# Two of the three products of a split-precision matmul as bf16, read with a step of two out of float32r tiles

## The chip, the cores and the metric

The kernel runs on the 8 cores of one Trainium2 chip (two dies: cores 0 to 3 and 4 to 7), each core with its own token slots and no traffic between cores. The time is the device time in microseconds of the slowest core. Matmuls run on TensorE, which also loads the stationary operand (the weights) of each; VectorE, ScalarE and GpSimd do the elementwise work, and the queue of SyncE fetches the weights.

## What is computed

One layer of a decoder: a half-step SwiGLU FFN, a mixer with three branches (dilated attention, causal pooling, attention into 256 memory tokens) and gates, a second FFN, and a last norm. Cut to what matters here:

```
def ffn_half(x, g, wg, wu, wd):
    h = rms_norm(x, g)
    return x + 0.5 * (silu(h @ wg) * (h @ wu)) @ wd

x = ffn_half(x, g_ffn1, w1_gate, w1_up, w1_down)          # 1024 -> 2816 -> 1024
u = rms_norm(x, g_mix);  p = u @ w_in                     # q, k, v, z, qm, gates
mem_k, mem_v = rms_norm(mem, g_mem) @ w_mem_kv
x = x + (sum_b sigmoid(gate_b) * (branch_b @ w_o_b)) @ w_out
x = ffn_half(x, g_ffn2, w2_gate, w2_up, w2_down)
y = rms_norm(x, g_final)
```

All tensors are float32.

## The kernel before, in words

Each core holds T = 704 token slots: 130 of its own (128 prompt tokens, one sample token, one spare) and the halo, older tokens whose keys, values and pooling inputs its own tokens need. The first FFN, the keys, the values and z are computed for all slots ("the halo's" matmuls), and so are the keys and values of the memory tokens. Queries, gates, the branches' output products, the output projection and the second FFN are for the 130 own columns only.

Weights come as a stream of 128 x 1024 float32 tiles (512 KB) through one DMA queue (SyncE) into a ring of four slots, with more slots in areas that come free later. ScalarE rounds each tile to float32r (`tile_high`, line 895), and VectorE, or GpSimd for some tiles (L1539), subtracts that from the raw tile (`tile_low`, line 1127). The place of the low part is chosen by `low_place`: for a tile of own columns (`for_own`) it is written as bf16, otherwise as float32r. Activations are split in the same way into `u[:, k, 0, :]` (high) and `u[:, k, 1, :]` (low), both float32r.

A product of two split operands takes three matmuls: high x high, low weight x high activation, high weight x low activation.

- `three` (L567, L568, L569) does so for the halo: three float32r matmuls into the same PSUM place. It is used by the first FFN (two loops: gate and up with 352 moving columns, down with 352), and by the jobs mem_k (256 columns), k (384, 386, 256, 258) and z (328).
- the jobs v and mem_v (L804, L805, L806) have the same three products with the activations as the stationary operand and 256 weight columns moving; in the v jobs of the sample token the stationary operand has two columns.
- `both` (L575, L577) is for own columns: the high weight in float32r times high and low activations side by side (260 columns), for every k block first, and then the low weight in bf16 times a bf16 copy of the activations (130 columns) for every block. A job has eight, four, two or one block.

TensorE runs them in a fixed order: first FFN gate/up (22 rounds of two tiles), down (22 tiles in two halves), then the list of jobs: mem_k, mem_v, k, q, v, z, qm, gate, pool, gate, branch, out, gate2/up2, down2, with the attention work between them. Before each tile it waits for that tile's low part (`ready`, L564). SyncE fetches a tile into a slot once TensorE has ended with the tile before it in that slot. The second FFN's and the output jobs' results are combined by VectorE, pair by pair (L1342).

Of the kernel before, what the change touches and what calls it, by code (L numbers as in the profile page):

```python
# [24 lines left out]
F32 = mybir.dt.float32  # L25
F32R = mybir.dt.float32r
BF16 = mybir.dt.bfloat16
ALU = mybir.AluOpType
# [3 lines left out]
P = 128  # L32
CORES = 8
D = 1024
KD = D // P
F = 2816
FT = F // P
# [10 lines left out]
GW = HG * DH  # L48
# [7 lines left out]
MEM = 256  # L56
# [12 lines left out]
HALF = T // 2  # L69
# [27 lines left out]
RING = 4  # L97
# [158 lines left out]
def for_own(t):  # L256

    return T_Q <= t < T_V or t >= T_QM
# [61 lines left out]
def decoder_step(nc, i, o):  # L320
    with ExitStack() as ctx:
# [46 lines left out]
        def area(at, *shape, dt=F32):  # L368
            n = int(np.prod(shape))
            ap = (hid if dt is F32 else hid_rounded)[:, at:at + n]  # L370
            names = "abc"[:len(shape)]
            if len(shape) == 1:
                return ap
            return ap.rearrange(f"p ({' '.join(names)}) -> p {' '.join(names)}", **dict(zip(names[1:], shape[1:])))
# [11 lines left out]

        mem = area(MEM_RAW, KD, MEM)
        mem_hl = area(MEM_HL, KD, 2, MEM, dt=F32R)
        mem_sq = u_flat[:, 0:KD * MEM].rearrange("p (k t) -> p k t", k=KD)
        gates_flat = gates[:, :, :].rearrange("p n t -> p (n t)")  # L390
        mem_rstd, mem_sum = gates_flat[:, 0:MEM], gates_flat[:, MEM:2 * MEM]
# [47 lines left out]

        x_slot = KD * T - 2 * TILE  # L440
        tile_raw = [w_raw[:, n, :] for n in range(RING)] + [x_flat[:, x_slot:x_slot + TILE]]
        tile_low = [w_low[:, n, :] for n in range(RING)] + [xr_flat[:, x_slot:x_slot + TILE]]
        tile_high = [w_high[:, n, :] for n in range(RING)] + [xr_flat[:, x_slot + TILE:x_slot + 2 * TILE]]
        hid_slots = (4 * TILE, 0, 2 * TILE, A_KT, A_V)
        for at in hid_slots:
            tile_raw.append(hid[:, at:at + TILE])
            tile_low.append(hid_rounded[:, at:at + TILE])
            tile_high.append(hid_rounded[:, at + TILE:at + 2 * TILE])
        tile_half = [w_low_half[:, n, 0:TILE] for n in range(RING)] + [xh_flat[:, 2 * x_slot:2 * x_slot + TILE]]
        tile_half += [hid_half[:, 2 * at:2 * at + TILE] for at in hid_slots]  # L450
        assert 6 * TILE <= ZONE and KD * NOWN * 3 <= 4 * TILE and 2 * LG_W + NPOOL * P <= x_slot


# [2 lines left out]
        for first in (KD, 0):  # L456
            of = slice(first, first + KD)
            tile_raw.append(u_rows[:, of, 0:P])
            tile_low.append(u_rounded_rows[:, of, 0:P])
            tile_high.append(u_rounded_rows[:, of, P:2 * P])  # L460
            tile_half.append(u_half_rows[:, of, 0:P])
        assert 2 * P <= Z0

        def low_place(t):
            return (tile_half if for_own(t) else tile_low)[SLOT[t]]

        def g_of(which, k):
            return gain[:, which * KD + k:which * KD + k + 1]
# [84 lines left out]
        def _(pe):  # L553
            def weight(t, b):
                n, at = SLOT[t], slice(b * P, (b + 1) * P)
                if n in U_SLOTS:
                    return tile_high[n][:, b, :], low_place(t)[:, b, :]
                return tile_high[n][:, at], low_place(t)[:, at]

            def ready(t):  # L560
                if on_pool(t):
# [1 line left out]
                else:  # L563
                    pe.wait_ge(w_split_low, t + 1 - sum(map(on_pool, range(t + 1))))  # L564

            def three(out, w, a_high, a_low, first, last):
                pe.matmul(out, w[0], a_high, start=first, stop=False)  # L567
                pe.matmul(out, w[1], a_high, start=False, stop=False)  # L568
                return pe.matmul(out, w[0], a_low, start=False, stop=last)  # L569

            def both(out, blocks, first, last):

# [25 lines left out]
            for f in range(FT):  # L598
                order = [(c, s) for c in range(2) for s in range(2)] if f == 0 else [(c, s) for s in range(2) for c in range(2)]
                if f >= 2:  # L600
                    pe.wait_ge(sem("gu_taken"), f - 1)
                if 2 <= f < 2 + len(BIAS_PARTS):
                    bias_rows(f - 2, 4 * (f % 2))
                for c, s in order:
                    ready(2 * f + s)
                    if f == 1 and (c, s) == (1, 0):
                        slot_stats(KD)
                    if f == 1 and (c, s) == (0, 1):
                        pe.wait_ge(sem("rooted"), 2)
                    for k in range(KD):  # L610
                        if f == 0 and s == 0:
                            pe.wait_ge(u_low, KD * c + k + 1)
                        cols = slice(c * HALF, (c + 1) * HALF)
                        last = three(ps[:, 4 * (f % 2) + 2 * s + c, 0:HALF], weight(2 * f + s, k), u[:, k, 0, cols],
                                     u[:, k, 1, cols], k == 0, k == KD - 1)
                    if c == 1:
                        last.then_inc((gate_done, up_done)[s], 1)


            for s in range(2):  # L620
                for f in range(FT):
                    e, t = s * FT + f, T_DOWN1 + (s * FT + f) // 2
                    ready(t)
                    pe.wait_ge(hs_low, e + 1)
                    for d in range(4):
                        if e == 0 and d % 2 == 0:
                            pe.wait_ge(hid_made, FT - 1 + d // 2)
                        for c in range(2):
                            b = 2 * d + c
                            if s and f == 0:  # L630
                                pe.wait_ge(x_added, b + 1)
                            cols = slice(c * HALF, (c + 1) * HALF)
                            last = three(ps[:, b, 0:HALF], weight(t, f % 2 * 4 + d), u[:, 4 + e % 4, 0, cols],
                                         u[:, 4 + e % 4, 1, cols], f == 0, f == FT - 1)
                            if f == FT - 1 and b < 7:
                                last.then_inc(down_done, 1)
                    if f % 2:
                        last.then_inc(w_used, 1)
# [136 lines left out]
            for j, job in enumerate(JOBS):  # L775
# [9 lines left out]
                if job.kind == "mem_k":  # L785
                    if j == 0:
                        pe.wait_ge(sem("mem_low"), 1)
                    for k in range(KD):
                        last = three(ps[:, bank, 0:MEM], weight(job.tiles[0], k), mem_hl[:, k, 0, :], mem_hl[:, k, 1, :],
                                     k == 0, k == KD - 1)  # L790
                elif job.kind in ("mem_v", "v"):
                    for k in range(KD):
                        n = SLOT[job.tiles[k // 4]]
                        w_h, w_l = (w[n][:, k % 4 * GW:(k % 4 + 1) * GW] for w in (tile_high, tile_low))
                        if job.kind == "mem_v":
                            cols, act, n = slice(at[1] * P, (at[1] + 1) * P), mem_hl, P
                        else:
                            g, b = at
                            sample = b == KEYS[g] // P
                            first = SLOT_S if sample else KEY0[g] + b * P  # L800
                            n = 2 if sample else P
                            cols, act = slice(first, first + n), u
                        out = ps[0:n, bank, 0:GW]
                        pe.matmul(out, act[:, k, 0, cols], w_h, start=k == 0, stop=False)  # L804
                        pe.matmul(out, act[:, k, 0, cols], w_l, start=False, stop=False)  # L805
                        last = pe.matmul(out, act[:, k, 1, cols], w_h, start=False, stop=k == KD - 1)  # L806
                elif job.kind in ("k", "z"):
                    if job.kind == "k":
                        g, c, first, n = at
# [3 lines left out]
                    for k in range(KD):  # L813
                        if j == FIRST["k"]:
                            pe.wait_ge(u_low, 2 * KD + k + 1)
                        last = three(ps[:, bank, 0:n], weight(job.tiles[0], k), u[:, k, 0, first:first + n],
                                     u[:, k, 1, first:first + n], k == 0, k == KD - 1)
                elif job.kind in ("q", "qm", "gate", "gate2", "up2"):
                    if j == FIRST["q"]:
                        pe.wait_ge(sem("u_half"), 1)  # L820
# [300 lines left out]
        def _(dve):  # L1121
            order = Order(dve, sem("dve_order"))

            def split_one(t):
                if not on_pool(t):
                    dve.wait_ge(w_split_high, t + 1)
                    dve.tensor_tensor(low_place(t), tile_raw[SLOT[t]], tile_high[SLOT[t]].bitcast(F32), ALU.subtract  # L1127
                                      ).then_inc(w_split_low, 1)

            splits = Splits(split_one)  # L1130
# [369 lines left out]
        def _(gp):  # L1500
# [35 lines left out]
            def split_one(t):  # L1536
                if on_pool(t):
                    gp.wait_ge(w_split_high, t + 1)
                    gp.tensor_tensor(low_place(t), tile_raw[SLOT[t]], tile_high[SLOT[t]].bitcast(F32), ALU.subtract  # L1539
                                     ).then_inc(w_pool_low, 1)  # L1540


# [280 lines left out]
```

## Time and profile before

| | us |
|---|---|
| runs shown (three) | 992.34, 1005.71, 1008.75 |
| median | 1005.71 |
| profiled execution, span of its slowest core (core 6) | 1005.7 |
| the same, fastest core (core 0) | 980.7 |
| TensorE matmuls busy, core 6 | 908.5 (6240) |
| VectorE, ScalarE, GpSimd busy, core 6 | 550.7, 353.2, 236.5 |

How to read it: one execution is recorded on all cores, and the page shows the slowest. A matmul's record overlaps the next one's, because the array is a pipeline and the end is modelled, so busy times of TensorE are no measure of its pace; the distance between two starts is. The granted clock is given as a share of 2.4 GHz, the full level. Some per cent of the matmul records can be missing.

### The profile page before, as it was taken

How to read it: one execution, taken by the hardware profiler on the slowest of the kernel's cores; microseconds unless marked ns; L12 is line 12 of the kernel's file. 1: busy time of each engine (PE TensorE's matmuls, PEld its weight loads, DVE VectorE, ACT ScalarE, POOL GpSimd, SP SyncE). 2: the span in 40 equal slices, each digit the busy share in tenths (PEclk: the TensorE clock that was granted, in tenths of full speed). 3: DMA queues.
4: the chain of work that ended last, by engine and by line, in shares of the span. 5: the costliest groups of instructions: out<-in, count | busy, mean ns of one | idle time of the engine just before them, and what ended most of it. 6: DMA issues, size and time to landing. Idle time of an engine off the chain costs nothing. (4 is left out here: it accounts for less than half of the span.)

```text
span 1005.7 us, 14532 instructions; the slowest of 8 cores (980.7 to 1005.7 us)
## 1 busy us (share of the span) xinstructions
PE 908.5 (90%) x6240; PEld 869.8 (86%) x6240; DVE 550.7 (55%) x722; ACT 353.2 (35%) x497; POOL 236.5 (24%) x163
## 2 busy tenths in 40 slices
PE   5899999999999999999999899999997566877676
PEld 5799999999999999999999898888887456776576
DVE  4532232323333334335447764438577897899975
ACT  6311212121221213333443532216455525655552
POOL 1400000000000000000100400324674943566653
PEclk9988888899999999999999899999897768999988
DMA  7111121111221222112322545687764646688860
GB/s 214 63 64 43 63 64 63 63 63 63 76 72 63 65 83 64 63 63 66 124 64 63 152 131 164 188 257 197 224 210 131 205 126 203 205 261 225 236 209 25
DMA packets 54384, 125.15 MB, mean 124 GB/s; under 512 B 4331, under 2 KB 28027, under 8 KB 54031
## 3 DMA queue, kind: packets, MB, share of 16 engines
q1 hardware_dynamic: 51376, 113.03, 36.5%
q0 software_dynamic: 2944, 11.19, 4.0%
q8 instruction: 50, 0.82, 0.3%
q14 instruction: 14, 0.11, 0.0%
HBM read 119.29 MB, written 4.91 MB: 123 GB/s over the span
## 5 line engine op out<-in xcount | busy, mean ns | idle before, releaser
L567 PE MATMUL ps<-u,w_high 128*128 128x352 f32 (+3 forms) x1112 | 369.2, 332 | 12.0 <-DVE w_low L1127 10.1
L569 PE MATMUL ps<-u,w_high 128*128 128x352 f32 (+3 forms) x1112 | 367.4, 330 | 0.0
L568 PE MATMUL ps<-u,w_low 128*128 128x352 f32 (+3 forms) x1112 | 366.7, 330 | 0.0
L567 PEld LDWEIGHTS ps<-u,w_high 128*128 128x128 f32 x1112 | 218.4, 196 | 14.8 <-issue 13.6
L568 PEld LDWEIGHTS ps<-u,w_low 128*128 128x128 f32 x1112 | 219.5, 197 | 0.2 <-issue 0.2
L569 PEld LDWEIGHTS ps<-u,w_high 128*128 128x128 f32 x1112 | 218.5, 196 | 0.0
L895 ACT ACTIVATE w_high<-w_low_full 128x1024 fp32r<-128x1024 f32 x142 | 148.5, 1052 | 119.6 <-DMA w_low_full<-in_w_stream 119.4
L1127 DVE TENSOR_TENSOR w_low<-w_low_full,w_high 128x1024 fp32r<-128x1024 f32 x85 | 109.5, 1290 | 86.5 <-ACT w_high L895 86.5
L930 ACT ACTIVATE act_tmp<-act_tmp 128x704 f32<-128x704 f32 x22 | 17.4, 792 | 265.5 <-DVE act_tmp L1174 265.5
L1526 POOL DMA_DIRECT2D hid_full<-in_mem x1 | 0.6, 557 | 348.4 <-DVE u L1163 348.4
L1174 DVE TENSOR_TENSOR act_tmp<-ps,rstd 128x704 f32<-128x704 f32 x22 | 19.6, 892 | 103.5 <-PE ps L569 103.5
L575 PE MATMUL ps<-u,w_high 128*128 128x260 f32 x328 | 53.8, 310 | 19.3 <-DVE u L1327 7.6
L1539 POOL TENSOR_TENSOR w_low_half<-w_low_full,w_high 128x1024 bf16<-128x1024 f32 x22 | 59.4, 2709 | 41.4 <-ACT w_high L895 41.4
L575 PEld LDWEIGHTS ps<-u,w_high 128*128 128x128 f32 x328 | 45.5, 203 | 25.5 <-issue 11.7
L1163 DVE TENSOR_TENSOR u<-hid_full,u 128x704 fp32r<-128x704 f32 x44 | 37.4, 889 | 50.3 <-ACT u L942 50.3
L942 ACT ACTIVATE u<-hid_full 128x704 fp32r<-128x704 f32 x44 | 32.4, 784 | 71.7 <-PE ps L569 71.7
L1127 DVE TENSOR_TENSOR w_low_half<-w_low_full,w_high 128x1024 bf16<-128x1024 f32 x35 | 48.8, 1397 | 10.7 <-ACT w_high L895 10.7
L1180 DVE TENSOR_TENSOR hid_full<-ps,rstd 128x704 f32<-128x704 f32 x22 | 19.5, 886 | 59.3 <-PE ps L569 59.3
L1539 POOL TENSOR_TENSOR hid_half<-hid_full,hid 128x1024 bf16<-128x1024 f32 x17 | 44.3, 2609 | 30.8 <-ACT hid L895 30.8
L1342 DVE TENSOR_REDUCE act_tmp<-ps 128x130 f32<-128x260 f32 x84 | 35.3, 420 | 15.7 <-PE ps L577 15.7
L1539 POOL TENSOR_TENSOR u_half<-u_full,u 128x1024 bf16<-128x1024 f32 x13 | 33.5, 2578 | 29.7 <-ACT u L895 29.7
L1458 DVE TENSOR_TENSOR hid_full<-act_tmp 128x130 f32<-128x130 f32 x22 | 35.9, 1631 | 2.1 <-ACT act_tmp L1110 1.0
(292 smaller groups left out, 1308.7 us busy)
## 6 DMA issues: line engine op xcount, KB each, us to landing
w_low_full<-in_w_stream SPq DMA_DIRECT2D x142, 512.0 KB, 3.9
hid_full<-in_w_stream SPq DMA_DIRECT2D x28, 512.0 KB, 4.7
u_full<-in_w_stream SPq DMA_DIRECT2D x21, 512.0 KB, 5.7
x_full<-in_w_stream SPq DMA_DIRECT2D x18, 512.0 KB, 5.1
x_full<-in_x SPq DMA_DIRECT2D x8, 352.0 KB, 10.9
out_k<-hid_full POOLq DMA_DIRECT2D x1, 1284.0 KB, 11.2
hid_full<-in_mem POOLq DMA_DIRECT2D x1, 1024.0 KB, 5.1
x_full<-bias_rows POOLq DMA_DIRECT2D x4, 256.0 KB, 6.3
```

The costliest lines, as they stand in the source:

```text
L567: pe.matmul(out, w[0], a_high, start=first, stop=False)
L568: pe.matmul(out, w[1], a_high, start=False, stop=False)
L569: return pe.matmul(out, w[0], a_low, start=False, stop=last)
L575: pe.matmul(out, w[0], a_pair, start=first and n == 0, stop=False, skip_group_check=True)
L895: act.activation(tile_high[SLOT[t]], tile_raw[SLOT[t]], ACT.Copy).then_inc(w_split_high, 1)
L942: act.activation(u[:, 4 + e % 4, 0, :], hid_f[:, f, :], ACT.Copy).then_inc(hs_high, 1)
L1127: dve.tensor_tensor(low_place(t), tile_raw[SLOT[t]], tile_high[SLOT[t]].bitcast(F32), ALU.subtract).then_inc(w_split_low, 1)
L1163: dve.tensor_tensor(u[:, 4 + e % 4, 1, :], hid_f[:, e % FT, :], u[:, 4 + e % 4, 0, :].bitcast(F32), ALU.subtract).then_inc(hs_low, 1)
L1174: dve.tensor_tensor(act_tmp[:, f % 2, :].rearrange("p (c t) -> p c t", c=2), ps[:, b:b + 2, 0:HALF], by_half, ALU.mult).then_inc(sem("gate ...
L1342: return dve.tensor_reduce(to, halves, AX_X, ALU.add)
L1458: dve.tensor_tensor(h2[:, f % H2_RING, :], pair[:, f % 2, :], pair[:, 2 + f % 2, :], ALU.mult).then_inc(sem("h2_made"), 1)
L1539: gp.tensor_tensor(low_place(t), tile_raw[SLOT[t]], tile_high[SLOT[t]].bitcast(F32), ALU.subtract).then_inc(w_pool_low, 1)
```

## The change

The second and third product of `three`, and of the v and mem_v jobs, take bf16 operands. The low part of every weight tile is now written as bf16 (`low_place` is gone, `tile_low` is what `tile_half` was). The high parts are not copied: the upper two bytes of a float32r element are read in place as bf16, through a view with a step of two (`top`, `u16`, `mem_hl16`, `tile_high16`). The low activations stay float32r in memory and are read the same way. The first product is unchanged.

```diff
+        mem_hl16 = mem_hl.bitcast(BF16)[:, :, :, 1::2]
+        u16 = u[:, :, :, :].bitcast(BF16)[:, :, :, 1::2]
...
-        tile_low = [w_low[:, n, :] for n in range(RING)] + [xr_flat[:, x_slot:x_slot + TILE]]
...
+        def top(rounded):
+
+            return rounded.bitcast(BF16)[:, 1::2]
+
+        tile_low = [w_low_half[:, n, 0:TILE] for n in range(RING)] + [xh_flat[:, 2 * x_slot:2 * x_slot + TILE]]
+        tile_high16 = [top(tile_high[n]) for n in range(RING + 1)]
...
-        def low_place(t):
-            return (tile_half if for_own(t) else tile_low)[SLOT[t]]
...
-            def three(out, w, a_high, a_low, first, last):
-                pe.matmul(out, w[0], a_high, start=first, stop=False)
-                pe.matmul(out, w[1], a_high, start=False, stop=False)
-                return pe.matmul(out, w[0], a_low, start=False, stop=last)
+            def three(out, w, act, act16, k, cols, first, last):
+                pe.matmul(out, w[0], act[:, k, 0, cols], start=first, stop=False)
+                pe.matmul(out, w[1], act16[:, k, 0, cols], start=False, stop=False)
+                return pe.matmul(out, w[2], act16[:, k, 1, cols], start=False, stop=last)
...
                         pe.matmul(out, act[:, k, 0, cols], w_h, start=k == 0, stop=False)
-                        pe.matmul(out, act[:, k, 0, cols], w_l, start=False, stop=False)
-                        last = pe.matmul(out, act[:, k, 1, cols], w_h, start=False, stop=k == KD - 1)
+                        pe.matmul(out, act16[:, k, 0, cols], w_l, start=False, stop=False)
+                        last = pe.matmul(out, act16[:, k, 1, cols], w_16, start=False, stop=k == KD - 1)
...
-                    dve.tensor_tensor(low_place(t), tile_raw[SLOT[t]], tile_high[SLOT[t]].bitcast(F32), ALU.subtract
+                    dve.tensor_tensor(tile_low[SLOT[t]], tile_raw[SLOT[t]], tile_high[SLOT[t]].bitcast(F32), ALU.subtract
                                       ).then_inc(w_split_low, 1)
```

The callers of `three` pass the pair of views and the block instead of two slices, `weight` returns the stepped view as a third part, and GpSimd's split gets the same edit as VectorE's.

## Rows read from the trace of the kernel before

**Rows 1.** The cores: span of each and mean granted clock.

```profile
core 0: 980.7 us, clock 0.958
core 6: 1005.7 us, clock 0.921
```

**Rows 2.** Windows, core 6: busy time by engine with instructions, clock, DMA share, GB/s.

```profile
core 6: us, PE busy (x) PEld busy (x) DVE busy (x) ACT busy (x) POOL busy (x), PEclk, DMA share, GB/s
60.00:200.00 140.00, 140.00 (x781) 137.51 (x780) 43.65 (x58) 22.41 (x24) 0.52 (x1) 0.81 0.18 61
220.00:360.00 140.00, 140.00 (x882) 140.00 (x881) 46.22 (x46) 25.71 (x28) 0.00 (x0) 1.00 0.21 69
...
860.00:1005.00 145.00, 107.65 (x1001) 96.85 (x998) 123.79 (x168) 74.52 (x132) 80.81 (x30) 0.95 0.67 196
```

**Rows 3.** The same window on core 0.

```profile
60.00:200.00 140.00, 140.00 (x885) 137.90 (x884) 48.13 (x63) 25.22 (x27) 0.52 (x1) 1.00 0.21 69
```

**Rows 4.** Timeline of TensorE (start, duration, instruction), full clock, 352 columns: first and last of 18.

```profile
319.70 0.32 PE L567 MATMUL ps<-u,w_high 128*128 128x352 f32 x1
...
322.41 0.32 PE L569 MATMUL ps<-u,w_high 128*128 128x352 f32 x1
```

**Rows 5.** Timeline, clock 0.5, 256 columns: first and last of 16.

```profile
568.03 0.41 PE L567 MATMUL ps<-hid,w_high 128*128 128x256 f32 x1
...
571.23 0.41 PE L567 MATMUL ps<-hid,w_high 128*128 128x256 f32 x1
```

**Rows 6.** Timeline, v jobs: 24 with two-column weights, then full ones (seven).

```profile
640.50 0.28 PE L804 MATMUL ps<-w_high,u 128*2 128x256 f32 x1
...
643.23 0.28 PE L804 MATMUL ps<-w_high,u 128*128 128x256 f32 x1
...
643.95 0.28 PE L804 MATMUL ps<-w_high,u 128*128 128x256 f32 x1
```

**Rows 7.** Timeline, full clock, a q job of eight blocks and the next's start.

```profile
618.62 1.22 PE L575 MATMUL ps<-u,w_high 128*128 128x260 f32 x8
619.68 0.64 PE L577 MATMUL ps<-ssum_half,w_low_half 128*128 128x130 bf16 x8
620.13 1.22 PE L575 MATMUL ps<-u,w_high 128*128 128x260 f32 x8
```

**Rows 8.** Timeline, full clock, starts of two branch jobs of four blocks.

```profile
819.66 0.73 PE L575 MATMUL ps<-x,w_high 128*128 128x260 f32 x4
...
820.44 0.73 PE L575 MATMUL ps<-x,w_high 128*128 128x260 f32 x4
```

**Rows 9.** Timeline, full clock, pool jobs of one block: first and third bf16 matmul.

```profile
754.04 0.23 PE L577 MATMUL ps<-x_half,w_low_half 128*128 128x130 bf16 x1
...
754.53 0.23 PE L577 MATMUL ps<-x_half,w_low_half 128*128 128x130 bf16 x1
```

**Rows 10.** Line 654, norm statistics: duration min/median/max, first and last start.

```profile
L654 PE MATMUL ps<-mean,ssum x22: 164/251/251, 576.3 to 578.5; 128*128 128x2 f32 x20, 128*2 128x2 f32 x2
```

**Rows 11.** Timeline, clock 0.5, branch jobs of two blocks and of four.

```profile
810.16 0.78 PE L575 MATMUL ps<-x,u 128*128 128x260 f32 x2
...
810.94 0.78 PE L575 MATMUL ps<-x,u 128*128 128x260 f32 x2
...
814.99 1.22 PE L575 MATMUL ps<-x,hid 128*128 128x260 f32 x4
...
816.41 1.21 PE L575 MATMUL ps<-x,u 128*128 128x260 f32 x4
```

**Rows 12.** Groups by line and shape, whole span: busy and mean ns, idle before.

```profile
L568 PEld LDWEIGHTS ps<-u,w_low 128*128 128x128 f32 x1112 | 219.5, 197 | 0.2 <-issue 0.2
L1127 DVE TENSOR_TENSOR w_low<-w_low_full,w_high 128x1024 fp32r<-128x1024 f32 x85 | 109.5, 1290 | 86.5 <-ACT w_high L895 86.5
L1127 DVE TENSOR_TENSOR w_low_half<-w_low_full,w_high 128x1024 bf16<-128x1024 f32 x35 | 48.8, 1397 | 10.7 <-ACT w_high L895 10.7
L577 PEld LDWEIGHTS ps<-ssum_half,w_low_half 128*128 128x128 bf16 x328 | 20.5, 103 | 2.2
```

More of the change, by code:

```diff
@@ L446, in decoder_step @@
             tile_raw.append(hid[:, at:at + TILE])
-            tile_low.append(hid_rounded[:, at:at + TILE])
+            tile_low.append(hid_half[:, 2 * at:2 * at + TILE])
             tile_high.append(hid_rounded[:, at + TILE:at + 2 * TILE])
-        tile_half = [w_low_half[:, n, 0:TILE] for n in range(RING)] + [xh_flat[:, 2 * x_slot:2 * x_slot + TILE]]
-        tile_half += [hid_half[:, 2 * at:2 * at + TILE] for at in hid_slots]
+            tile_high16.append(top(tile_high[-1]))
         assert 6 * TILE <= ZONE and KD * NOWN * 3 <= 4 * TILE and 2 * LG_W + NPOOL * P <= x_slot
@@ L458, in decoder_step @@
             tile_raw.append(u_rows[:, of, 0:P])
-            tile_low.append(u_rounded_rows[:, of, 0:P])
+            tile_low.append(u_half_rows[:, of, 0:P])
             tile_high.append(u_rounded_rows[:, of, P:2 * P])
-            tile_half.append(u_half_rows[:, of, 0:P])
+            tile_high16.append(tile_high[-1].bitcast(BF16)[:, :, 1::2])
         assert 2 * P <= Z0
-        def low_place(t):
-            return (tile_half if for_own(t) else tile_low)[SLOT[t]]
         def g_of(which, k):
@@ L556, in weight @@
                 if n in U_SLOTS:
-                    return tile_high[n][:, b, :], low_place(t)[:, b, :]
-                return tile_high[n][:, at], low_place(t)[:, at]
+                    return tile_high[n][:, b, :], tile_low[n][:, b, :], tile_high16[n][:, b, :]
+                return tile_high[n][:, at], tile_low[n][:, at], tile_high16[n][:, at]
             def ready(t):
@@ L613, in _ @@
                         cols = slice(c * HALF, (c + 1) * HALF)
-                        last = three(ps[:, 4 * (f % 2) + 2 * s + c, 0:HALF], weight(2 * f + s, k), u[:, k, 0, cols],
-                                     u[:, k, 1, cols], k == 0, k == KD - 1)
+                        last = three(ps[:, 4 * (f % 2) + 2 * s + c, 0:HALF], weight(2 * f + s, k), u, u16, k, cols, k == 0,
+                                     k == KD - 1)
                     if c == 1:
@@ L632, in _ @@
                             cols = slice(c * HALF, (c + 1) * HALF)
-                            last = three(ps[:, b, 0:HALF], weight(t, f % 2 * 4 + d), u[:, 4 + e % 4, 0, cols],
-                                         u[:, 4 + e % 4, 1, cols], f == 0, f == FT - 1)
+                            last = three(ps[:, b, 0:HALF], weight(t, f % 2 * 4 + d), u, u16, 4 + e % 4, cols, f == 0,
+                                         f == FT - 1)
                             if f == FT - 1 and b < 7:
@@ L788, in _ @@
                     for k in range(KD):
-                        last = three(ps[:, bank, 0:MEM], weight(job.tiles[0], k), mem_hl[:, k, 0, :], mem_hl[:, k, 1, :],
-                                     k == 0, k == KD - 1)
+                        last = three(ps[:, bank, 0:MEM], weight(job.tiles[0], k), mem_hl, mem_hl16, k, slice(0, MEM), k == 0,
+                                     k == KD - 1)
                 elif job.kind in ("mem_v", "v"):
@@ L793, in _ @@
                         n = SLOT[job.tiles[k // 4]]
-                        w_h, w_l = (w[n][:, k % 4 * GW:(k % 4 + 1) * GW] for w in (tile_high, tile_low))
+                        w_h, w_l, w_16 = (w[n][:, k % 4 * GW:(k % 4 + 1) * GW] for w in (tile_high, tile_low, tile_high16))
                         if job.kind == "mem_v":
-                            cols, act, n = slice(at[1] * P, (at[1] + 1) * P), mem_hl, P
+                            cols, act, act16, n = slice(at[1] * P, (at[1] + 1) * P), mem_hl, mem_hl16, P
                         else:
@@ L801, in _ @@
                             n = 2 if sample else P
-                            cols, act = slice(first, first + n), u
+                            cols, act, act16 = slice(first, first + n), u, u16
                         out = ps[0:n, bank, 0:GW]
                         pe.matmul(out, act[:, k, 0, cols], w_h, start=k == 0, stop=False)
-                        pe.matmul(out, act[:, k, 0, cols], w_l, start=False, stop=False)
-                        last = pe.matmul(out, act[:, k, 1, cols], w_h, start=False, stop=k == KD - 1)
+                        pe.matmul(out, act16[:, k, 0, cols], w_l, start=False, stop=False)
+                        last = pe.matmul(out, act16[:, k, 1, cols], w_16, start=False, stop=k == KD - 1)
                 elif job.kind in ("k", "z"):
@@ L815, in _ @@
                             pe.wait_ge(u_low, 2 * KD + k + 1)
-                        last = three(ps[:, bank, 0:n], weight(job.tiles[0], k), u[:, k, 0, first:first + n],
-                                     u[:, k, 1, first:first + n], k == 0, k == KD - 1)
+                        last = three(ps[:, bank, 0:n], weight(job.tiles[0], k), u, u16, k, slice(first, first + n), k == 0,
+                                     k == KD - 1)
                 elif job.kind in ("q", "qm", "gate", "gate2", "up2"):
@@ L1538, in split_one @@
                     gp.wait_ge(w_split_high, t + 1)
-                    gp.tensor_tensor(low_place(t), tile_raw[SLOT[t]], tile_high[SLOT[t]].bitcast(F32), ALU.subtract
+                    gp.tensor_tensor(tile_low[SLOT[t]], tile_raw[SLOT[t]], tile_high[SLOT[t]].bitcast(F32), ALU.subtract
                                      ).then_inc(w_pool_low, 1)
```

## The prediction

> **What bounds the kernel now.** I read the spans and granted clocks of the cores first. Core 6, the slowest, took 1005.7 us at a mean clock of 0.921, core 0 took 980.7 us at 0.958 [rows 1]. The windows say where the slow die lost it: between 60 and 200 us core 6 is granted 0.81 of full clock and issues 781 matmuls, core 0 in the same stretch 1.00 and 885 [rows 2, 3]. Next, what sets the pace. In both windows of the first FFN TensorE is busy for all 140 us while VectorE and ScalarE are busy for a third of it or less, so to about 564 us the time is the number of matmuls times their spacing. Later it isn't: in the last 145 us TensorE is busy 108 us and VectorE 124 [rows 2]. A busy time of a matmul says little, since the records overlap (330 ns each, one every 160); the spacing of starts is what counts, so all prices below are spacings from the timeline.
>
> The spacing is not set by columns alone. At the 1.2 GHz level 256 columns take (571.23 - 568.03)/15 = 213.3 ns, exactly one column a cycle [rows 5]. At the 2.4 GHz level that would be 106.7 ns, and 352 columns 146.7 ns. Measured at full clock: 352 columns (322.41 - 319.70)/17 = 159.4 ns [rows 4], 256 columns 0.72/6 = 120 ns, and 256 columns behind weights only two columns wide 2.73/24 = 113.8 ns [rows 6]. So a float32r matmul carries an overhead of about 13 ns whatever its width, about 7 ns where the next weight load is tiny, and none that can be seen once the clock is lower: at 0.81 the spacing is 140/781 = 179 ns, and 352 columns at 0.81 of 2.4 GHz are 181 ns. One group of three on one k block costs 3 x 159.4 = 478 ns at full clock, and 3 x 179.3 = 538 ns at 0.81.
>
> **What the change touches.** First FFN: 44 gate and up tiles x 16 groups, 22 down tiles x 16 groups = 1056 groups of three. mem_k 32, mem_v 32, k 64, v 104, z 32: 264 more. So 1320 groups, 3960 of the kernel's 6240 matmuls. In each the first product stays float32r, and the second and third, with their weight loads, become bf16, read with a step of two out of 4-byte elements. The number of matmuls, loads, columns and DMAs stays. All a group can save is overhead: 478 - 3 x 146.7 = 38 ns.
>
> **The price of a bf16 product next to a float32r one.** The kernel's own-token jobs already do this with 260 float32r and 130 bf16 columns. A dense job of eight and eight takes 620.13 - 618.62 = 1.51 us [rows 7], one of four and four 820.44 - 819.66 = 0.78 us [rows 8]. The difference divided by four is 182.5 ns for one more float32r and one more bf16 product; 390 columns are 162.5 ns, so the two overheads sum to 20 ns, and with 13 for float32r, 7 are left for bf16. In the job of four there remain 780 - 4 x 182.5 = 50 ns, once a job. That is a price for going from float32r to bf16 and back, or the first float32r load showing behind a 54 ns bf16 matmul. How long such a load is: the statistics matmuls, with two columns behind full-width 4-byte weights, start every (578.5 - 576.3)/21 = 105 ns [rows 10]. So 51 ns stick out, which is all of the 50. Here every bf16 matmul has 256 columns or more (107 ns), so nothing sticks out. Alternation one by one is harder: the pool jobs take (754.53 - 754.04)/2 = 245 ns [rows 9], 62 over 182.5, less 51 for the load: 11 ns for the two switches. At the 1.2 GHz level two and two take 810.94 - 810.16 = 0.78 us; 780 columns are 650, the load is twice as long and sticks out 210 - 108 = 102, so 28 ns for the switches [rows 11]. Four and four take 1.42 [rows 11], 1300 of it columns: 18 ns.
>
> **The sum for a group at full clock.** Columns 440. Bf16 overhead 2 x 7 = 14. Float32r overhead between 7 (tiny load behind it) and 13 (four-byte load behind it); behind it now stands a bf16 load, whose record is 103 ns against 197 [rows 12], so I take 10. Switches between 0 (job of four) and 11 (pool jobs): 6. Sum 470 against 478: 8 ns gained. Bounds: 440 + 7 = 447 with bf16 overhead and switches at nothing (31 gained); 440 + 3 x 13 + 11 = 490 where a stepped read costs the overhead of a float32r read (12 lost), since it walks over the same bytes. No row shows a stepped bf16 read; I exclude half rate because float32r reads four bytes a column at full rate already.
>
> At 0.81 the columns hide every overhead, so nothing is gained, and the switches lie between the 11 of full clock and the 28 of half clock, or nothing. I take 12 lost; bounds 0 and 28.
>
> **The sum for the profiled execution.** The stretch at 0.81 is about 160 us long (its window and the clock around it), 160/0.538 = 297 groups. The other 1023 run at full clock: 1023 x 8 = 8.2 us gained, 297 x 12 = 3.6 lost, together 4.6 us: 1005.7 - 4.6 = 1001.1. I say 1001.
>
> **What hides the rest.** VectorE now writes the low weight halves of the 90 halo tiles as bf16: 1397 ns instead of 1290 by the means of the two forms [rows 12], 90 x 107 ns = 10 us. In the FFN it lies under TensorE (VectorE 44 us busy of 140, [rows 2]); a tile lasts 16 x 478 ns = 7.6 us and the split is a fifth of it. If the cover were gone it would cost up to 0.1 us for a tile. ScalarE, the DMAs and their slots are unchanged: a tile comes free when its last matmul ends, so an earlier end pulls the next fetch with it. What is gained before 564 us moves everything behind it. Of the 264 groups after it some gain may be lost to waits for tiles; at 8 ns each they are worth 2 us.
>
> A page speaks of the loads: by the Trainium skill, "TensorE: Matmul & The Clock Gate", section on weight-path perf modes, a 128-wide non-fp32 weight load goes faster over four ports, strided or packed. The two records above agree for packed ones. It would change nothing here, as a load of either kind lies under a 147 ns matmul.
>
> **Rivals.**
> 1. *Forecast: overheads shrink and switches take most of it back.* 1001, its own range 986 to 1022. For it: rows 7 to 9 price both in this very kernel.
> 2. *The overhead goes wholly.* A group at 447: 1023 x 31 = 32 us, with nothing lost at 0.81, gives 974. For it: 7 ns behind the tiny weights shows that part of the overhead belongs to the load. Against: the bf16 jobs still show 7.
> 3. *The clock cap goes.* All of die 1 is at 0.81 for 160 us here, core 0 is not; if that follows from what the array draws, narrower operands may lift it. The 297 groups would take 470 instead of 538: 20 us, and with the 8.2 it gives 977. Against: a third of the matmuls stay float32r, and nothing in the trace ties the cap to the type. The Trainium skill, same page, the part on the clock gate, calls 13/16 of the clock a current limit of a whole die that depends on the data; the 0.81 of one die alone agrees, and by that rule this rival could come true.
> 4. *Slower: a switch costs more between wide matmuls, or a stepped read does.* In each group the array goes to bf16 and back. If the whole 62 ns of the pool jobs were switches and no load, a group would be 440 + 13 + 14 + 62 = 529: 1023 x 51 = 52 us, and by the same reading of half clock (130 ns over two and two) some 95 ns at 0.81, 28 us: 1086. It decides from about 498 ns a group, 20 us in 1023. At the stepped-read bound of 490 it is 1005.7 + 12.3 + 297 x 28 ns = 1026. Against: the 105 ns load accounts for all of the 50. The Trainium skill, "SBUF — State Buffer", the note on cachelines, holds that bf16 can be stepped by up to eight elements without loss; by that the stepped read is free, and no row here shows it.
> 5. *Nothing changes in the engine*: the forms of the second and third product would stay 4-byte. It would give 1006 and lies inside the forecast.
>
> **Numbers.** Forecast with 5: 0.66. Rival 2: 0.09. Rival 3: 0.11. Rival 4: 0.14. About 2% is what a measurement of this kernel can tell from no change; 2 and 3 are beyond it on the fast side, 4 on the slow one: faster 0.20, same 0.66, slower 0.14. The range reaches from rivals 2 and 3 (974, 977) to the stepped-read bound: 973 to 1024. The runs shown have the median 1005.71, equal to the profiled span, and a lowest of 992.34, near what core 6 would take without the cap (1005.7 - 297 x 60 ns = 988). Without it the same sum gives 988 - 1320 x 8 ns = 977.
>
> **What would show it.** In the first FFN at full clock: starts of the three products 470 ns apart in sum, the bf16 ones some 154 each, so 893 matmuls instead of 882 in a window of 140 us. Where the stretch is at 0.81: 179 to 184 each. L568 and L569 as bf16 with loads of some 100 ns. L1127 near 1.3 to 1.4 us, with no wait of TensorE on it that wasn't there. I am wrong if the group lies under 455 or above 490, or if the halo's savings vanish in waits on tiles.

## The result, and the profile after

The changed kernel is slower by about one per cent: the ratio to the kernel before is 1.0124 (95% interval 1.0107 to 1.014), where the forecast was a small gain. The medians of all 22 runs go the other way, 1004.5 us against 1009.0; they can't be compared, because 16 of the runs of before took 1005 us and more, like the profiled one, whose die 1 was granted 0.81 of the clock for a while [rows 2], and only five of the changed kernel's were slow (1022 us and more), so the ratio is taken over the others (medians of 991 us before and 1004 us after).

Two cores of the changed kernel and its fastest: span and mean granted clock. Both dies run at the same clock (0.954 in the median of each), and every core takes longer than core 0 did before [rows 1]:

```profile
core 1: 999.8 us, clock 0.950
...
core 5: 1000.4 us, clock 0.953
core 6: 991.4 us, clock 0.958
```

The windows of its slowest core (5), columns as in [rows 2]. TensorE is still busy throughout, VectorE still a third of the time, but at full clock TensorE issues 866 and 862 matmuls in 140 us, where 885 [rows 3] and 882 [rows 2] were issued before. Loads of weights are down from 140 us to 86:

```profile
60.00:200.00 140.00, 140.00 (x866) 86.33 (x865) 46.69 (x62) 25.18 (x27) 0.52 (x1) 1.00 0.22 65
220.00:360.00 140.00, 140.00 (x862) 86.92 (x861) 45.33 (x45) 25.18 (x27) 0.00 (x0) 1.00 0.22 68
```

The groups by line and shape: the two correction products and their loads are bf16, these loads take half as long as before (96 and 101 ns against 197), and VectorE's split, now all bf16, takes 1293 ns on average [rows 12]:

```profile
L571 PE MATMUL ps<-u,w_high 128*128 128x352 f32 x1056 | 479.7, 454 | 12.8 <-DVE w_low_half L1131 10.5 <-issue 1.9 <-DVE u L1139 0.4
L572 PE MATMUL ps<-u,w_low_half 128*128 128x352 bf16 x1056 | 350.1, 332 | 0.0
L573 PE MATMUL ps<-u,w_high 128*128 128x352 bf16 x1056 | 336.9, 319 | 0.0
L571 PEld LDWEIGHTS ps<-u,w_high 128*128 128x128 f32 x1112 | 210.7, 189 | 81.3 <-issue 13.8 <-DVE u L1139 1.3 <-DVE w_low_half L1131 1.1
L1131 DVE TENSOR_TENSOR w_low_half<-w_low_full,w_high 128x1024 bf16<-128x1024 f32 x120 | 155.0, 1293 | 95.1 <-ACT w_high L899 94.8
L573 PEld LDWEIGHTS ps<-u,w_high 128*128 128x128 bf16 x1112 | 112.4, 101 | 0.0
L572 PEld LDWEIGHTS ps<-u,w_low_half 128*128 128x128 bf16 x1112 | 107.3, 96 | 140.2 <-issue 7.3
```

The timeline of TensorE on core 5 at full clock. From the first to the last line shown are 25 groups, (332.08 - 319.86)/25 = 489 ns each; before it was 478 [rows 4]. A count in a window gives up to 4 ns less (3 x 140 us / 862 is 487, over 866 it is 485; before, 882 and 885 give 476 and 475). The record of a float32r matmul now begins under the bf16 one ahead of it, so the three starts are no equal steps, and only the group as a whole can be read:

```profile
319.83 0.32 PE L573 MATMUL ps<-u,w_high 128*128 128x352 bf16 x1
319.86 0.45 PE L571 MATMUL ps<-u,w_high 128*128 128x352 f32 x1
320.15 0.33 PE L572 MATMUL ps<-u,w_low_half 128*128 128x352 bf16 x1
320.32 0.32 PE L573 MATMUL ps<-u,w_high 128*128 128x352 bf16 x1
...
332.08 0.45 PE L571 MATMUL ps<-u,w_high 128*128 128x352 f32 x1
```

These are groups of the gate and up part. In the down part a group takes 485 ns (core 1, 25 groups from 449.65 to 461.77 us) against 476 before (from 449.92 to 461.83).

The weight loads of the first stretch show where a change of type bites. The float32r load (L571, 319.84) starts with the bf16 matmul before its own (L573, 319.83), and the second bf16 load (L573, 320.16) with the matmul of L572: each is a matmul ahead. The first bf16 load (L572) starts at 320.15, together with its own matmul: behind a float32r matmul the bf16 load was not taken ahead. The groups above show the same over the whole run: 140.2 us of idle time before the 1112 loads of L572, none before those of L573.

```profile
319.84 0.19 PEld L571 LDWEIGHTS ps<-u,w_high 128*128 128x128 f32 x1
320.15 0.10 PEld L572 LDWEIGHTS ps<-u,w_low_half 128*128 128x128 bf16 x1
320.16 0.10 PEld L573 LDWEIGHTS ps<-u,w_high 128*128 128x128 bf16 x1
```

Where the time came from, on core 1, which has full clock in the first FFN in both profiles. Before, its first q job, a sample v job's start and end, and its first z job start at:

```profile
598.42 1.14 PE L575 MATMUL ps<-u,w_high 128*128 128x260 f32 x8
...
632.88 0.28 PE L804 MATMUL ps<-w_high,u 128*2 128x256 f32 x1
...
635.60 0.28 PE L804 MATMUL ps<-w_high,u 128*128 128x256 f32 x1
...
649.84 0.32 PE L567 MATMUL ps<-u,w_high 128*128 128x328 f32 x1
```

and after:

```profile
607.43 1.22 PE L579 MATMUL ps<-u,w_high 128*128 128x260 f32 x8
...
641.75 0.36 PE L808 MATMUL ps<-w_high,u 128*2 128x256 f32 x1
...
646.00 0.38 PE L808 MATMUL ps<-w_high,u 128*128 128x256 f32 x1
...
661.58 0.42 PE L571 MATMUL ps<-u,w_high 128*128 128x328 f32 x1
```

The first q job comes 9.0 us later. The slower groups of the first FFN would give 704 x 11 + 352 x 9 ns = 10.9 us; two waits near its start, for a tile's low part and for GpSimd, are together 1.7 us shorter than before. Between q and z 2.7 us more are lost (54.15 us instead of 51.42). There are three sample v jobs there, with weights two columns wide, and the one shown takes 4.25 us instead of 2.72. The two differences are the whole of it: this core took 988.2 us before and 999.8 after, and from z to the end 338.4 and 338.2.

### The profile page after: what moved, and what is told of

The parts are those of the page before. It is cut to its first block and busy times, and to the rows that moved or that the text cites. A ratio compares the mean times of both kernels' runs of the same rounds, so it can differ in the third digit from the quotient of the medians.

```text
span 1000.4 us, 14532 instructions; the slowest of 8 cores (991.4 to 1000.4 us)
## 1 busy us (share of the span) xinstructions
PE 901.7 (90%) x6240; PEld 637.5 (64%) x6240; DVE 547.9 (55%) x722; ACT 352.2 (35%) x497; POOL 236.9 (24%) x163
## 5 line engine op out<-in xcount | busy, mean ns | idle before, releaser
L571 PE MATMUL ps<-u,w_high 128*128 128x352 f32 (+3 forms) x1112 | 504.0, 453 | 12.8 <-DVE w_low_half L1131 10.5
L572 PE MATMUL ps<-u,w_low_half 128*128 128x352 bf16 (+3 forms) x1112 | 368.0, 331 | 0.0
L573 PE MATMUL ps<-u,w_high 128*128 128x352 bf16 (+3 forms) x1112 | 354.2, 319 | 0.0
L571 PEld LDWEIGHTS ps<-u,w_high 128*128 128x128 f32 x1112 | 210.7, 189 | 81.3 <-issue 13.8
L1131 DVE TENSOR_TENSOR w_low_half<-w_low_full,w_high 128x1024 bf16<-128x1024 f32 x120 | 155.0, 1293 | 95.1 <-ACT w_high L899 94.8
L572 PEld LDWEIGHTS ps<-u,w_low_half 128*128 128x128 bf16 x1112 | 107.3, 96 | 140.2 <-issue 7.3
L573 PEld LDWEIGHTS ps<-u,w_high 128*128 128x128 bf16 x1112 | 112.4, 101 | 0.0
L579 PEld LDWEIGHTS ps<-u,w_high 128*128 128x128 f32 x328 | 45.8, 204 | 25.1 <-issue 12.1
L899 ACT ACTIVATE hid<-hid_full 128x1024 fp32r<-128x1024 f32 x28 | 29.1, 1045 | 18.6 <-DMA hid_full<-in_w_stream 18.6
```

The lines of the kernel that those rows point to most:

```text
L571: pe.matmul(out, w[0], act[:, k, 0, cols], start=first, stop=False)
L572: pe.matmul(out, w[1], act16[:, k, 0, cols], start=False, stop=False)
L573: return pe.matmul(out, w[2], act16[:, k, 1, cols], start=False, stop=last)
L579: pe.matmul(out, w[0], a_pair, start=first and n == 0, stop=False, skip_group_check=True)
L899: act.activation(tile_high[SLOT[t]], tile_raw[SLOT[t]], ACT.Copy).then_inc(w_split_high, 1)
L1131: dve.tensor_tensor(tile_low[SLOT[t]], tile_raw[SLOT[t]], tile_high[SLOT[t]].bitcast(F32), ALU.subtract).then_inc(w_split_low, 1)
```

## Experiments

Theory B is that the type changes in each group cost the time, theory A that it is the stepped read. The expectations give each its condition. All group times are of the gate and up part of the first FFN at full clock, from the timeline as the distance of equal lines; a count is that of matmuls in the window 60 to 200 us. Where a product takes the wrong operand or loses its lower bits, only the time is of use.

**Moving columns packed.** Low activations are written as bf16 in a row, and both corrections move them. The second product so takes the low instead of the high activations.

```diff
+        u_low16 = u_all_half[:, :, 1, 0:T]
...
+            def ffn_three(out, w, k, cols, first, last):
+                pe.matmul(out, w[0], u[:, k, 0, cols], start=first, stop=False)
+                pe.matmul(out, w[1], u_low16[:, k, cols], start=False, stop=False)
+                return pe.matmul(out, w[2], u_low16[:, k, cols], start=False, stop=last)
```

> In the first FFN the second and third product move packed bf16 columns (step one) instead of stepped ones; both read the low activations, so the second product is of the wrong operand and only the time counts. Weights as in the changed kernel. After the change a group of three takes 489 ns at full clock against 478 before. Theory A (a stepped read of the moving columns costs the overhead of a float32r read, 13 ns or more instead of 5 to 7): the group falls by 12 to 20 ns to 469 to 477, the run to some 985. Theory B (the overhead comes from going to bf16 and back in each group): the group stays at 485 to 491, the run near 1002.

Measured: 994.2 us in one run, beside 993.8 for the kernel before (median of 13). Timeline of core 0, two starts of the first product 25 groups apart, 11.89 us, so 476 ns a group:

```profile
319.76 0.44 PE L577 MATMUL ps<-u,w_high 128*128 128x352 f32 x1
...
331.65 0.45 PE L577 MATMUL ps<-u,w_high 128*128 128x352 f32 x1
```

The two stepped reads of the moving columns so cost 13 ns a group, some 6 a product. The group is where theory A put it (469 to 477); the run, expected at some 985, is not. Theory B as the whole cause (485 to 491) falls. But all changes of type are still there, in a group that is hardly shorter than the 478 of before: what they cost is left to the next runs.

**Stationary columns packed.** The third product takes the packed low weights (in place of the high ones).

```diff
+            def packed_weight(t, b):
+                w = weight(t, b)
+                return w[0], w[1], w[1]
```

> In the first FFN the third product takes its weights from the packed low tile instead of the stepped high tile (wrong operand, only the time counts); moving columns stay stepped. Theory A and B both: no change, 487 to 491 ns a group. A third theory C (a stepped weight load disturbs the stream): the group falls by 5 ns or more.

Measured: 1004.1 us in one run, 868 matmuls in the window against 866, and 12.19 us over 25 groups against 12.22. A stepped weight load is free or nearly so: theory C falls. The loads' records agree: 101 ns for the third product's stepped load in the groups above, 100 packed here. By the Trainium skill, "TensorE: Matmul & The Clock Gate", section on weight-path perf modes, the fast load is to be had strided or packed, and these two records bear it out.

```profile
60.00:200.00 140.00, 140.00 (x868) 86.33 (x867) 47.16 (x62) 25.19 (x27) 0.52 (x1) 1.00 0.21 65
```

**By type.** Eight float32r products first, then their sixteen bf16 ones.

```diff
+                for out, w, k, cols, first, last in products:
+                    pe.matmul(out, w[0], u[:, k, 0, cols], start=first, stop=False, skip_group_check=True)
+                done = []
+                for out, w, k, cols, first, last in products:
+                    pe.matmul(out, w[1], u16[:, k, 0, cols], start=False, stop=False, skip_group_check=True)
+                    done.append(pe.matmul(out, w[2], u16[:, k, 1, cols], start=False, stop=last, skip_group_check=True))
```

> In the first FFN the eight float32r products of a tile's part are issued first and the sixteen bf16 ones behind them, so the type changes twice for 24 matmuls instead of twice for three. Operands as in the changed kernel, stepped. Theory B (switches cost 20 to 25 ns a group): the group falls to 467 to 470 ns and the run to some 980, faster than before the change. Theory A (stepped reads): the group falls by at most the 11 ns of two switches that the pool jobs gave, to 478 to 489.

Measured: 993.7 us, ratio to before 0.9993 (0.9976 to 1.0009). Timeline of core 7: from one block's first product to the next block's is 3.78 us, 472 ns a group (other blocks there take up to 3.83), with the same stepped operands that took 489. Theory B's group came within 2 to 5 ns, and theory A's 478 to 489 falls:

```profile
320.98 1.57 PE L577 MATMUL ps<-u,w_high 128*128 128x352 f32 x8
322.39 0.33 PE L580 MATMUL ps<-u,w_low_half 128*128 128x352 bf16 x1
322.56 0.32 PE L581 MATMUL ps<-u,w_high 128*128 128x352 bf16 x1
322.71 0.32 PE L580 MATMUL ps<-u,w_low_half 128*128 128x352 bf16 x1
...
324.76 0.45 PE L577 MATMUL ps<-u,w_high 128*128 128x352 f32 x1
```

The first bf16 matmul behind the float32r ones takes 0.17 us, the others 0.155: the price is paid once a block. The time fell only to that of before, not to theory B's 980, though a group is 6 ns under before's. On core 1 the first FFN starts at 16.48 us, where the changed kernel started at 10.52, since the first tile now waits for all eight activation blocks; and at the start of each half of the down part stand waits of 2.76 and 1.55 us, where the changed kernel had one of 1.91:

```profile
16.48 2.69 PE L577 MATMUL ps<-u,w_high 128*128 128x352 f32 x8 [16.48 <-DVE u L1152]
...
362.24 1.53 PE L577 MATMUL ps<-u,w_high 128*128 128x352 f32 x8 [2.76 <-DVE hid_full L1203]
...
448.92 1.54 PE L577 MATMUL ps<-u,w_high 128*128 128x352 f32 x8 [1.55 <-DVE x_full L1213]
```

From the first q to the first z job, where the halo's jobs still alternate, it takes 55.4 us on that core, against 51.42 before.

**Second product only.** The third stays in float32r.

```diff
-                return pe.matmul(out, w[2], act16[:, k, 1, cols], start=False, stop=last)
+                return pe.matmul(out, w[0], act[:, k, 1, cols], start=False, stop=last)
```

> The halo's three-term matmuls keep the third product in float32r; only the second is bf16 with stepped moving columns (the v and mem_v jobs as in the changed kernel). Theory B: the two switches stay, and the group stays near 489 ns. Theory A: one stepped read instead of two; with 13 ns for a float32r product and about 16 for a stepped one, 482 to 486 ns.

Measured: 1011.3 us in one run. Timeline of core 0, 25 groups in 12.25 us, 490 ns each: theory B's 489, and not A's 482 to 486. One bf16 product between two of float32r costs about as much as two: undoing half the change gives nothing back. In the down part a group even takes 497 ns, against 485 in the changed kernel; why is open.

```profile
319.75 0.32 PE L571 MATMUL ps<-u,w_high 128*128 128x352 f32 x1
...
332.00 0.32 PE L571 MATMUL ps<-u,w_high 128*128 128x352 f32 x1
```

**Pairs.** As by type, with blocks of two groups (`some = products[n:n + 2]`).

> In the first FFN the products go in sixes: two float32r, then the four bf16 ones of the same two blocks, so the type changes twice for two groups. A group took 489 ns with two changes, 471 with two changes for eight groups. If each change has its own price (19 ns a pair, theory B): 471 + 19/2 - 2 = 478 to 481 ns a group. If the price comes from the order of single weight loads (theory D: it goes as soon as two loads of one kind stand together): 470 to 473.

Measured: 998.3 us in one run. Timeline of core 0: 24 groups in 11.49 us, 479 ns each. Theory B holds (478 to 481), theory D (470 to 473) falls: the price is one per change of type and halves with their number.

```profile
319.57 0.61 PE L580 MATMUL ps<-u,w_high 128*128 128x352 f32 x2
...
331.06 0.61 PE L580 MATMUL ps<-u,w_high 128*128 128x352 f32 x2
```

**All bf16.** The first product too, without its lower bits, so that no type changes in `three`.

```diff
-                pe.matmul(out, w[0], act[:, k, 0, cols], start=first, stop=False)
+                pe.matmul(out, w[2], act16[:, k, 0, cols], start=first, stop=False)
```

> Every product of the halo's groups in k-, z-, mem_k jobs and in the first FFN is bf16, the first one too (the high x high product loses its lower bits, so only the time counts). No change of type is left in them. If stepped bf16 products cost 155 ns each and the changes are the rest (theory B): 464 to 467 ns a group in the first FFN. If a stepped product costs more whatever stands before it (theory A): 480 or more.

Measured: 978.0 and 1000.2 us, the second with two cores at a mean clock of 0.92 to 0.93 and 16 to 22 us longer than the rest. Timeline of core 1 in the first: 19 steps in 2.96 us, 156 ns each, 467 a group. Theory B holds (464 to 467), theory A (480 or more) falls. A stepped bf16 product has an overhead of 156 - 147 = 9 ns.

```profile
319.77 0.32 PE L572 MATMUL ps<-u,w_low_half 128*128 128x352 bf16 x1
...
322.73 0.32 PE L573 MATMUL ps<-u,w_high 128*128 128x352 bf16 x1
```

**Wide weights in the sample v jobs**, run twice.

```diff
-                            n = 2 if sample else P
+                            n = P
```

> The changed kernel with one edit: the three v jobs of the sample token load 128 columns of activations as weights instead of two (the same row is read out). After the change such a job takes 24 x 176 ns = 4.2 us, before it 24 x 113.5 = 2.7 us, while the v jobs with full weights stay at 120 ns. If narrow bf16 weights are the cause (theory E), each of the three jobs falls to 24 x 120 = 2.9 us and the run gains 3 to 4 us. If it is the sample columns' place or the job's waits, 0.

Measured: 995.99 to 999.03 us in four runs. The kernel before, beside it on the same chip, had cores at a mean clock of 0.92 or less in each of its 11 runs (1007 us and more), so a comparison would be one of clocks. Repeated beside the changed kernel itself:

> The changed kernel itself, beside the two others on the same chip. At the granted clock of an undisturbed die it took 1.2% longer than the kernel before, so 1.010 to 1.015 again and near 1003 us.

> The changed kernel with 128 instead of two columns of weights in the three sample v jobs, beside the changed kernel on one chip. Theory E (narrow bf16 weights next to float32r cost 62 ns a matmul): 3 to 5 us under the changed kernel, a ratio to the kernel before of 1.006 to 1.010. If the jobs' time is hidden behind the attention work that follows: the same as the changed kernel.

Measured: the changed kernel 1003.5 us, ratio 1.0113 (1.0082 to 1.0144), and with wide weights 1001.2 us, ratio 1.0091 (1.0063 to 1.012), beside 992.4 before. From the first q to the first z job on core 1 it is 50.75 us, against 54.15 after and 51.42 before:

```profile
604.44 0.62 PE L579 MATMUL ps<-u,w_high 128*128 128x260 f32 x3
...
655.19 0.40 PE L571 MATMUL ps<-u,w_high 128*128 128x328 f32 x1
```

For the jobs theory E holds (3.4 us over three). The median fell by 2.3 us only, less than the 3 to 5 expected, and the intervals overlap; where the rest went is open. It isn't behind z on this core, which takes 337.5 us from the first z job to its end, against 338.2 in the changed kernel.

**Everything together.** By type in the FFN and in the halo's jobs (the first tile as changed), low activations of the FFN packed, wide sample weights; run twice.

```diff
+        u_low16 = u_all_half[:, :, 1, 0:T]
...
+                    if f == 0 and s == 0:
+                        for k in range(KD):
+                            pe.wait_ge(u_low, KD * c + k + 1)
+                            last = by_type(products[k:k + 1])[-1]
+                    else:
+                        last = by_type(products)[-1]
```

> Everything together: in the first FFN and in the halo's jobs all float32r products of a block of eight first and the bf16 ones behind them (the very first tile as in the changed kernel, so that it starts as early), the first FFN's low activations written and moved as packed bf16, and full weights in the sample's v jobs. Theory B and A together: 471 - 7 = 464 ns a group in the first FFN, that is 1056 x 25 ns = 26 us under the changed kernel, 4 us more from the v jobs: near 972, some 2% faster than the kernel before.

Measured: 997.2 us median, lowest 978.3, beside 1009.6 before, on the same chip as wide sample weights. In five of the seven runs some cores had a mean clock of 0.93 or less. On another chip:

> The version with everything together, beside the kernel before on a chip where that is not held at 0.81 of the clock: 978 against 991 to 993, a ratio of 0.983 to 0.988.

Measured: 981.1 us against 992.4, ratio 0.9881 (0.9858 to 0.9904), just outside the 0.983 to 0.988 expected, and 9 us over the 972 of the first expectation; waits of 2.76 and 1.60 us at the two halves of the down part (core 0) are in it as in by type, the rest of the 9 is open. It is faster than both kernels. Core 0 has 904 matmuls in the window, and on its timeline four blocks from 315.31 to 330.27 us give 467 ns a group, 5 to 6 under by type for one packed product; that confirms the price of the step from a second side.

```profile
60.00:200.00 140.00, 140.00 (x904) 102.78 (x902) 48.97 (x64) 25.18 (x27) 0.52 (x1) 1.00 0.20 69
```

## Why the prediction was wrong

The view of the kernel was right: the first FFN is the matmuls' spacing, columns set all but 38 ns of a group, and the change can only trade overheads. The price list was wrong.

- **The switches (the step that failed).** They were put at 0 to 11 ns a pair, 6 taken. By type a group is 489 - 472 = 17 ns shorter with seven eighths of a pair less, so the measured pair is 19 ns; pairs (479, half a pair less) gives 20. The prediction got 11 out of the pool jobs by subtracting 51 ns of exposed load from the 62 left over [rows 9, 10], as if load and switch simply added up and the load were as long as the spacing of narrow matmuls. The loads of the changed kernel show what goes with a switch: the bf16 load behind a float32r matmul isn't taken ahead. That this is the whole of the 19 ns is likely, but not shown. How the 50 ns of [rows 8] divide is still open; if a pair costs 19 there too, some 31 are left for the load, not 51.
- **Bf16 overhead.** 7 ns taken from contiguous reads of 130 columns, 9 measured with a step (all bf16), of which 6 are the step (moving packed). That leaves 3 for a packed product of 352 columns, not the 7 of the q jobs; the difference is open. For two products it is 4 ns more than predicted. The prediction's upper bound of 13 wasn't reached. The rule of the Trainium skill, "SBUF — State Buffer", the note on cachelines, that bf16 can be stepped by up to eight elements for free, does not agree with these 6 ns: the measurement decides.
- **Float32r overhead.** 10 was taken in the hope that a shorter load behind it helps. What is left, 489 - 440 - 18 - 19, is 12, a remainder and not a measurement of its own: next to nothing gained against 13.
- So the sum 470 should have been 440 + 12 + 18 + 19 = 489, which the stated bound of 490 just held, for another reason: it had the stepped read at 13 and the switches at 11. It is 19 ns over the sum in the gate and up part and 15 in the down part, so 18.7 us in the 1056 groups. The three errors are 13 for the switches, 4 for bf16 and 2 for float32r; the kernel got slower instead of faster by the first.
- **Missed altogether:** the two-column weights of the sample v jobs. Their 24 groups were counted among the v groups at 8 ns of gain each, and lost 1.5 us a job of eight groups, 64 ns a matmul. The timeline of [rows 6] had them; the prediction used it for the overhead alone.
- **The forecast time.** 1001 lies near the median of 1004.5, but not for its reasons: it was made for an execution with a die at 0.81. Without that the prediction said 977 from 988, and it went from about 991 to 1004. The upper end of the range, 1024, is 2 us under the 1026 that rival 4's own sum gives for the stepped-read bound.
- **Rival 2** (the overhead goes wholly) fell: even without a switch a group is 467. **Rival 4** was right in direction and mechanism, a switch that costs more between wide matmuls, though far from its 62 ns and short of the point at 498. **Rival 5** fell, the forms are bf16.
- **Rival 3 (the clock cap)** is open. No run was made to force the cap. On one chip the kernel before had cores at a mean clock of 0.92 or less in 11 of 11 runs, the changed kernel with wide sample weights in none of 4, and the version with everything together had some at 0.93 or less in 5 of 7; on another chip it was 1 of 13 before and 2 of 10 by type. A low mean clock is no slow core by itself (in the shorter run of all bf16, core 5 took 974.6 us at 0.925), but the cap still falls on kernels with bf16 corrections, and whether more rarely for their type isn't shown. In the first profile of everything together cores 6 and 7 were at 0.81 while core 4, on the same die, was at full clock. The window on core 4 and on core 6:

```profile
60.00:200.00 140.00, 140.00 (x904) 102.76 (x903) 49.33 (x64) 25.18 (x27) 0.52 (x1) 1.00 0.21 69
60.00:200.00 140.00, 140.00 (x778) 98.76 (x777) 43.18 (x58) 22.37 (x24) 0.52 (x1) 0.81 0.19 61
```

  So the limit of a whole die, which the prediction takes from the Trainium skill, agrees with before's profile and not with this one, and here the measurement decides. The two rows show besides that what gave 11 ns a group at full clock against before (467 for 478) gives nothing at 0.81: 778 matmuls against before's 781 [rows 2], as the prediction had it. What one pair of changes in every group costs at 0.81, put at 12 ns, was not measured.
- **VectorE's split** was rightly put under TensorE, with no new wait (10.5 us on core 5 before L571, 10.1 before L567 in the kernel before). Its price was not there: 107 ns more for a bf16 result was the difference of two forms from different stages. In the same stage, 20 to 560 us on core 1, before and after, both forms take the same:

```profile
L1127 DVE TENSOR_TENSOR w_low<-w_low_full,w_high 128x1024 fp32r<-128x1024 f32 x72 | 93.7, 1302 | 75.1 <-ACT w_high L895 75.0
L1131 DVE TENSOR_TENSOR w_low_half<-w_low_full,w_high 128x1024 bf16<-128x1024 f32 x68 | 88.7, 1306 | 75.4 <-ACT w_high L899 75.4
```

## What to carry to other kernels

Before a product is made cheaper in its type, look at what stands between two of another type: mixed in turn with float32r, the bf16 corrections cost 19 ns a group here for the changes of type alone, and the kernel lost 1.2%, while the same products ordered by type, with packed low parts and full-width weights, gained 1.2%. A price taken from another place by subtracting a second effect is a bound from one side only; the forecast should keep the whole remainder as its other bound. A mean over the whole run compares stages as well as forms: read two forms in one stage. Look for the odd shapes (here two-column weights) in every job that an edit touches.

## What was not expected of the hardware

Narrow weights were much worse to mix than wide ones. With 128 columns of weights a v group of float32r, bf16, bf16 takes 641.75 - 641.40 = 0.35 us, a little less than the 0.36 before; with two columns a group takes 642.36 - 641.75 = 0.61 for the first and 0.52 for later ones, before 0.34 [rows 6]. Timeline of core 1 after:

```profile
641.40 0.36 PE L808 MATMUL ps<-x,u 128*128 128x256 f32 x1
...
641.75 0.36 PE L808 MATMUL ps<-w_high,u 128*2 128x256 f32 x1
642.04 0.27 PE L809 MATMUL ps<-w_low_half,u 128*2 128x256 bf16 x1
642.15 0.28 PE L810 MATMUL ps<-w_high,u 128*2 128x256 bf16 x1
642.36 0.28 PE L808 MATMUL ps<-w_high,u 128*2 128x256 f32 x1
```

The loads show it in both directions: neither the bf16 load behind float32r nor the float32r load behind bf16 is taken ahead, each with 0.23 us of idle before it in the first group. With wide weights only the first of the two is late.

```profile
642.04 0.08 PEld L809 LDWEIGHTS ps<-w_low_half,u 128*2 128x2 bf16 x1 [0.23 <-issue]
...
642.36 0.08 PEld L808 LDWEIGHTS ps<-w_high,u 128*2 128x2 f32 x1 [0.23 <-issue]
```
